# Norm-row transposes issued from the weight-load queue, one root for four staged norm rows, and projections ordered q, k, v, g, u in a hybrid decoder block

### What does this kernel compute?

```python
def rmsnorm(x, gain):
    y = x * rsqrt(mean(x * x, axis=-1) + EPS);  return y * gain

def swiglu(x, w1, w3, w2):                       # D_FF = 2816
    return (silu(x @ w1) * (x @ w3)) @ w2

h = x                                            # (8, 4096, 1024) float32
h = h + 0.5 * swiglu(rmsnorm(h, ffn1_norm), ffn1_w1, ffn1_w3, ffn1_w2)
u = rmsnorm(h, mix_norm)
u_pool, q, k, v, g = split(u @ w_in)             # five parts, 512 columns each
a = pool_mixer(u_pool, pool_w, pool_scale)       # trailing means over 2, 4, 8, 16 tokens
b = retention(q, k, v, g, ret_norm)              # rope on q and k, 4 heads, chunks of 128
h = h + concatenate([a, b]) @ w_out
h = h + 0.5 * swiglu(rmsnorm(h, ffn2_norm), ffn2_w1, ffn2_w3, ffn2_w2)
out = rmsnorm(h, final_norm)
```

### What was edited?

All DMA transposes move from ScalarE's program to SyncE's, at fixed places in the stream of weight loads. In the staged norms the four squares come first, followed by one root over the four columns and one reciprocal over the four columns; the staged squares start two or three units earlier and the staged scalings one or two later. The norm rows of the odd tiles of a first norm are computed beside rows 4 to 7 of the down projection. The input projections run q for all four rows, then k for all four, then v, g, u, and PSUM banks and ring slots are handed on accordingly. At the start, the second tile's rows are normed and transposed before the first unit's silu and the second gate unit.

```diff
# slots of the ring come free part by part
-                return s_proj, i * 20 + (7, 8, 12, 16, 20)[k // 2]
+                return s_proj, i * 20 + 4 * (k // 2) + 4
# TensorE
             def projections(ti):
                 adds = h_before["wo", ti]
                 for c in range(NTT):
-                    if c < 2:
-                        e.wait_ge(s_h, adds - 3 + 2 * c)
-                    else:
-                        e.wait_ge(s_ev, ti * 16 + c - 1)
-                    project(ti, 2 * c, 0, c)
-                    if c < 2:
-                        e.wait_ge(s_h, adds - 2 + 2 * c)
-                    else:
-                        e.wait_ge(s_rkb, ti * 4 + c - 1)
-                    project(ti, 2 * c + 1, 1, c)
+                    e.wait_ge(s_h, adds - 3 + c)
+                    project(ti, c, 0, c)
+                for c in range(NTT):
+                    e.wait_ge(s_ev, ti * 16 + 1 + c)
+                    project(ti, 4 + c, 1, c)
                     if c == 2:
                         qk_transpose(ti, 0)
                 for c in range(NTT):
-                    (the wait alternated between s_ev and s_rkb)
+                    e.wait_ge(s_rkb, ti * 4 + 1 + c)
                     project(ti, 8 + c, 2, c)
...
-                if (f, sub) == (0, 1):
+                if (f, sub) == (1, 0):
                     for tt in range(NTT):
                         tr(1, tt)
# ScalarE: norm() is split; norm1, norm_mix, norm2 call both parts for a single row
+            def root(n, lo, hi):
+                e.wait_ge(s_sq, 4 * n + hi)
+                e.activation(out=rt[:, lo:hi], in_=ssq[:, lo:hi], func=AF.Sqrt,
+                             bias=eps_t[:], scale=1.0 / D).then_inc(s_rt, hi - lo)
...
             for p in range(NP):
                 projections(2 * p)
                 for r, (f, sub) in enumerate(units_of(0)):
                     silu(*cover(2 * p)[:2], f, sub)
                     retention_piece(2 * p, r)
-                    if 16 <= r < 20:
-                        norm_mix(2 * p + 1, r - 16)
-                for tt in range(NTT):
-                    transpose_mix(2 * p + 1, tt)
+                    if 14 <= r < 18:
+                        square_mix(2 * p + 1, r - 14)
+                    if r == 17:
+                        root(norm_no["nm", 2 * p + 1], 0, NTT)
                 projections(2 * p + 1)
                 for r, (f, sub) in enumerate(units_of(1)):
                     silu(*cover(2 * p + 1)[:2], f, sub)
                     retention_piece(2 * p + 1, r)
-                    if 14 <= r < 18:
-                        norm2(2 * p, r - 14)
-                for tt in range(NTT):
-                    transpose_x("n2", 2 * p, tt)
+                    if 11 <= r < 15:
+                        square2(2 * p, r - 11)
+                    if r == 14:
+                        root(norm_no["n2", 2 * p], 0, NTT)
                 for tt in range(NTT):
                     norm2(2 * p + 1, tt)
-                    transpose_x("n2", 2 * p + 1, tt)
                 if p < last:
                     for tt in range(NTT):
                         norm_mix(2 * p + 2, tt)
-                        transpose_mix(2 * p + 2, tt)
# VectorE (one place of three alike)
-                    if 16 <= r < 20:
-                        norm_mix(2 * p + 1, r - 16)
+                    if r == 18:
+                        inverse(norm_no["nm", 2 * p + 1], 0, NTT)
+                    if 18 <= r < 22:
+                        scale_mix(2 * p + 1, r - 18)
# SyncE: transpose_x and transpose_mix come from ScalarE's program unchanged
+            def rows_x(kind, ti):
+                for tt in range(NTT):
+                    transpose_x(kind, ti, tt)
+            def rows_mix(ti):
+                for tt in range(NTT):
+                    transpose_mix(ti, tt)
+            mix_from = {place[(*cover_key(i), F0[1] - 1)] + 11: i + 1 for i in range(0, NT, 2)}
+            part_end = {place[(*cover_key(i), NF - 1)]: i for i in range(1, NT, 2)}
             for n in range(len(stream)):
                 s = n % NS
                 st, i, k = stream[n]
+                if n in mix_from:
+                    rows_mix(mix_from[n])
+                if n - 7 in part_end:
+                    rows_x("n2", part_end[n - 7] - 1)
+                if n - 11 in part_end:
+                    rows_x("n2", part_end[n - 11])
+                if n - 13 in part_end and part_end[n - 13] + 1 < NT:
+                    rows_mix(part_end[n - 13] + 1)
+                if n - 7 == place[("a1", 0, NF - 1)]:
+                    rows_x("n1", 2)
+                    rows_x("n1", 3)
+                if n - 9 == place[("a1", 0, NF - 1)]:
+                    rows_mix(0)
+                for p in range(last - 1):
+                    if n - 7 == place[("a2", p, NF - 1)]:
+                        rows_x("n1", 2 * p + 4)
+                        rows_x("n1", 2 * p + 5)
                 if n >= LAG:
                     store_block(n - LAG)
                 (wait for the slot, then the load of block n)
```

More of the change, by code:

```diff
@@ L177, in cover, with cover_key @@
             return (p + 1, 0, half) if p < last else (last - 1, 1, half)
+        def cover_key(i):
+            p, ff, _ = cover(i)
+            return "a2" if ff else "a1", p
         def unit(p, ff, f, sub):
@@ L593, in scalar_program, with square @@
         def scalar_program(e):
-            def norm(n, src, tt):
+            def square(n, src, tt):
                 i = 4 * n + tt
@@ L603, in norm, with square1 @@
                              accum_out=ssq[:, tt:tt + 1]).then_inc(s_sq, 1)
[L604 to L608, removed]
+            def root(n, lo, hi):
+                e.wait_ge(s_sq, 4 * n + hi)
+                e.activation(out=rt[:, lo:hi], in_=ssq[:, lo:hi], func=AF.Sqrt,
+                             bias=eps_t[:], scale=1.0 / D).then_inc(s_rt, hi - lo)
+            def square1(ti, tt):
                 p, sub = divmod(ti, 2)
@@ L611, in norm1, with square_mix, square2, norm_mix @@
                     e.wait_ge(x_sem[p][4 * sub + tt], 16)
-                    norm(norm_no["n1", ti], hbuf[p][:, 4 * sub + tt, :], tt)
+                    square(norm_no["n1", ti], hbuf[p][:, 4 * sub + tt, :], tt)
                 else:
                     e.wait_ge(xs_sem[tt], 16 * (ti - 3))
-                    norm(norm_no["n1", ti], xs[:, tt, :], tt)
-            def norm_mix(ti, tt):
+                    square(norm_no["n1", ti], xs[:, tt, :], tt)
+            def square_mix(ti, tt):
                 p, sub = divmod(ti, 2)
                 e.wait_ge(s_h, h_down(p, 0, 1, 1, 4 * sub + tt))
-                norm(norm_no["nm", ti], hbuf[p % 2][:, 4 * sub + tt, :], tt)
-            def norm2(ti, tt):
+                square(norm_no["nm", ti], hbuf[p % 2][:, 4 * sub + tt, :], tt)
+            def square2(ti, tt):
                 p, sub = divmod(ti, 2)
                 e.wait_ge(s_h, h_wout(ti, 1, tt))
-                norm(norm_no["n2", ti], hbuf[p % 2][:, 4 * sub + tt, :], tt)
+                square(norm_no["n2", ti], hbuf[p % 2][:, 4 * sub + tt, :], tt)
+            def norm1(ti, tt):
+                square1(ti, tt)
+                root(norm_no["n1", ti], tt, tt + 1)
+            def norm_mix(ti, tt):
+                square_mix(ti, tt)
+                root(norm_no["nm", ti], tt, tt + 1)
+            def norm2(ti, tt):
+                square2(ti, tt)
+                root(norm_no["n2", ti], tt, tt + 1)
             def final_norm(p, row):
@@ L644, in evict_T @@
                              func=AF.Copy).then_inc(s_xTa, 1)
[L646 to L660, removed]
             def silu(p, ff, f, sub):
@@ L670, in take_q @@
                 n = ti * 4 + c
-                e.wait_ge(s_proj, ti * 20 + 2 * c + 1)
+                e.wait_ge(s_proj, ti * 20 + 1 + c)
                 if n >= 2:
                     e.wait_ge(s_rq, n - 1)
-                e.activation(out=qs32[c % 2][:], in_=psum[4 + 2 * (c % 2)][:], func=AF.Copy).then_inc(s_ev, 1)
+                e.activation(out=qs32[c % 2][:], in_=psum[4 + c][:], func=AF.Copy).then_inc(s_ev, 1)
             def take_v(ti, c):
@@ L711, in projections @@
                 take_q(ti, 2)
+                take_q(ti, 3)
                 take_qkT(ti, 0)
-                take_q(ti, 3)
                 take_v(ti, 0)
@@ L800, in scalar_program @@
             evict_T(0, 2)
[L801 to L805, removed]
+            for tt in range(NTT):
+                norm1(1, tt)
             evict_T(1, 0)
@@ L808, in scalar_program @@
             for r, (f, sub) in enumerate(units_of(0)):
-                if r > 0:
-                    silu(0, 0, f, sub)
+                silu(0, 0, f, sub)
                 if r == 3:
@@ L823, in scalar_program @@
                 silu(0, 0, f, sub)
-                if 14 <= r < 18:
-                    norm1(2, r - 14)
+                if 11 <= r < 15:
+                    square1(2, r - 11)
+                if r == 14:
```

(94 more changed lines are left out.)

6 lines of the change are left out of this document (1 added, 5 removed).

### What did one profiled run look like?

One profiled execution on the slowest core, in us unless ns is written; L12 is line 12 of the kernel. 1 busy time (PEld: TensorE's weight loads), 2 busy tenths in 40 slices (PEclk: granted clock), 3 DMA queues, 4 the chain that ended last, 5 costly groups with the idle time before them and its releaser, 6 DMA issues.

```text
span 2439.3 us, 34352 instructions; the slowest of 8 cores (2416.8 to 2439.3 us)
## 1 busy us (share of the span) xinstructions
PE 2323.3 (95%) x11484; PEld 1077.1 (44%) x11484; DVE 860.3 (35%) x1385; ACT 842.8 (35%) x1551; POOL 235.6 (10%) x296
## 2 busy tenths in 40 slices
PE   6998799999899989999989999999999999999998
PEld 3443344444344434445434444444544444444443
DVE  3222533233322263334332237233345234243224
ACT  4104254056210435505521045531543532542012
POOL 1000210120000022012000003002003003000000
PEclk9999899999899999999999999999999999999999
DMA  9978444543765858243352234633244233244222
GB/s 236 237 172 143 78 121 108 127 124 109 181 145 130 210 129 273 77 104 114 116 130 70 87 118 119 221 98 102 92 114 132 80 98 122 70 121 150 76 78 96
DMA packets 176616, 311.42 MB, mean 128 GB/s; under 512 B 102848, under 2 KB 107072, under 8 KB 176448
## 3 DMA queue, kind: packets, MB, share of 16 engines
q1 hardware_dynamic: 67728, 233.34, 27.8%
q0 software_dynamic: 14496, 50.37, 13.1%
q10 hardware_dynamic: 94224, 25.51, 6.4%
HBM read 277.75 MB, written 58.72 MB: 138 GB/s over the span
## 4 chain that ended last, share of the span: by engine, by line
PE 78%; ACT 6%; issue 4%; ACTq 4%; DVE 3%; DMA 3%; POOL 1%; DVEq 0%; SPq 0%; POOLq 0%
PE ps L326 44%; PE ps L341 18%; PE ps L352 9%; PE ps L551 5%; ACT xnb L602 3%; ACTq L651 3%; DVE xnb L888 2%; DMA ring<-wf 1%; ACTq L659 1%; ACT L667 1%; DMA ring<-scr 1%; ACT rt L605 1%; ACT silu L667 1%; DMA h<-x 1%; ACT L605 1%
## 5 line engine op out<-in xcount | busy, mean ns | idle before, releaser
L326 PE MATMUL ps<-xnT,ring 128*128 128x512 bf16 x5632 | 1245.9, 381 | 18.1 <-ACT silu L667 16.0
L326 PEld LDWEIGHTS ps<-xnT,ring 128*128 128x128 bf16 x5632 | 549.6, 98 | 673.5 <-issue 34.7
L341 PE MATMUL ps<-ring,actT 128*128 128x512 bf16 x2816 | 621.1, 382 | 37.4 <-DVE h L940 37.3
L932 DVE TENSOR_TENSOR actT<-silu,ps 128x512 bf16<-128x512 f32 x352 | 240.6, 687 | 888.6 <-PE ps L326 744.3
L667 ACT ACTIVATE silu<-ps 128x512 f32<-128x512 f32 x352 | 208.9, 597 | 725.0 <-PE ps L326 724.1
L341 PEld LDWEIGHTS ps<-ring,actT 128*128 128x128 bf16 x2816 | 276.5, 99 | 379.4 <-issue 55.4
L352 PE MATMUL ps<-ring,xmT 128*128 128x512 bf16 x1280 | 297.7, 387 | 32.3 <-DMA ring<-wf 17.1
L940 DVE SCALAR_TENSOR_TENSOR h<-ps,h 128x512 f32<-128x512 f32 x256 | 174.4, 689 | 299.7 <-PE ps L341 299.7
L352 PEld LDWEIGHTS ps<-ring,xmT 128*128 128x128 bf16 x1280 | 124.0, 99 | 180.4 <-issue 51.3
L602 ACT ACTIVATE xnb<-h 128x1024 bf16<-128x1024 f32 x80 | 84.2, 1052 | 201.2 <-DVE h L940 109.7
L674 ACT ACTIVATE qs<-ps 128x512 f32<-128x512 f32 x32 | 19.1, 596 | 307.6 <-PE ps L352 298.2
(11 more groups left out here) (73 smaller groups left out, 1061.0 us busy)
## 6 DMA issues: line engine op xcount, KB each, us to landing
ring<-scr SPq DMA_DIRECT2D x281, 512.0 KB, 4.1
ring<-wf POOLq DMA_DIRECT2D x95, 512.0 KB, 8.1
scr<-ring SPq DMA_DIRECT2D x80, 512.0 KB, 6.2
h<-x SPq DMA_DIRECT2D x32, 512.0 KB, 9.9
y<-h SPq DMA_DIRECT2D x32, 512.0 KB, 7.1
mix_t<-x SPq DMA_DIRECT2D x16, 512.0 KB, 6.0
gain<-gains ACTq DMA_DIRECT2D x4, 512.0 KB, 10.4
rope<-c_rope SPq DMA_DIRECT2D x8, 256.0 KB, 3.8
```

Source lines behind the costliest of these rows:

```text
L326: r = e.matmul(out=psum[2 * (u % 2) + half][:], lhsT=w[:, half, kc, :], rhs=xnT[:, kc, sub * T:(sub + 1) * T], start=(kc == 0), stop=(kc = ...
L341: r = e.matmul(out=psum[4 + row % 4][:], lhsT=actT[:, f, row * 128:(row + 1) * 128], rhs=w[:, m % 4, :], start=(f == 0), stop=(f == nf - 1))
L932: e.tensor_tensor(out=actT[:, f % FH[0], sub * T:(sub + 1) * T], in0=silu_t[u % 2][:], in1=psum[2 * (u % 2) + 1][:], op=ALU.mult).then_inc ...
```

### What were the times without the change?

| what | value |
|---|---|
| median of 3 runs | 2437.99 us |
| the profiled execution: own time | 2440.8 us |
| the profiled execution: span of the slowest core | 2439.3 us (8 cores: 2416.8 to 2439.3) |
| TensorE matmuls busy | 2323.3 us, 95% of the span |
| ScalarE, VectorE, GpSimd busy | 842.8, 860.3, 235.6 us |
| granted TensorE clock, mean of the slowest core | 0.986 |
| gate and up matmuls (L326) | 5632, 1245.9 us busy, 18.1 us idle before |
| down matmuls (L341) | 2816, 621.1 us busy, 37.4 us idle before |
| projection matmuls (L352) | 1280, 297.7 us busy, 32.3 us idle before |
| ScalarE table loads at L667 and L605 | 81 and 52, 1283 ns each |
| DMA, HBM read and written | 277.75 and 58.72 MB, 138 GB/s over the span |

### Faster or slower?

Faster: a run takes 3.5% less time than it did.

The changed kernel takes 2357.41 us (median of 4 runs, 2351.68 to 2357.77) against 2440.32 us for the kernel before in the same measurement (4 runs, 2437.93 to 2444.31). The ratio is 0.9653, 95% interval 0.9632 to 0.9675: about 83 us less.

What follows compares the result with a forecast made beforehand. TensorE was taken to set the end almost everywhere, its matmuls filling 95% of the span, so only its waits could be won. 27 + 12 + 16 + 5 - 14 = 46 us off 2438 gave 2392 us, range 2372 to 2424 us.

Steps and rivals of the forecast that it cites:

- About 27 us of the 37.3 to go: Down projection: of TensorE's 37.3 us of waits for VectorE's add, about 27 us go with the transposes on SyncE.
- 12 of 16.0 us: Gate matmuls: of 16.0 us of waits for silus, 12 us go, in two long waits where ScalarE comes late from transposes.
- About 5 us of slow clock: TensorE: fewer long stops return about 5 us lost to slow clock.
- 10 and 6 us: Projections, q first for all rows: 10 of 11.5 us on reloaded and 6 of 17.1 us on cast blocks go.
- I count nothing: Shared roots save ScalarE table loads under gate matmuls, where TensorE hardly waits; nothing counted.
- 14 us against it: Costs of 14 us: mixing norm's last transposed row needed sooner, query eviction paced by GpSimd, SyncE's waits amid weight loads.
- The way to a slower time: SyncE: ring loads 3 us late behind each of 22 transpose groups add 66 us, near 2458 us; slower's chance 0.05.

### Why was the prediction wrong in size?

The prediction said faster, by 46 us to 2392 us; measured were 83 us. The direction and the mechanism were right. The step that failed is the price of a stop that is taken away: of 37.3 us of waits for VectorE's adds it counted 27, though all went, and for matmuls that run slowly after a stop it counted 5 us, where the changed kernel gained 19 us beyond its waits.

- **Main cause, confirmed.** In the kernel before, ScalarE's program had, row by row, square, root, transpose. The transpose waits until VectorE has scaled the row, and the next square stands behind it; VectorE then stands for that row's root with finished banks behind it. The two engines moved in lock step at 4.8 to 5.2 us per row, where TensorE finishes a row in 2.16 us. Moving the transposes to SyncE alone made the kernel before faster by 64 us (ratio 0.9737, two executions); putting them back alone in the changed kernel cost 71 us. Changing only their order on ScalarE, with all 88 still issued there, brought 45 us (ratio 0.9817): most of the cost was what stood behind each transpose, not the issuing itself. The Trainium skill (PSUM — Partial Sum Buffer, Engine vs sequencer instructions) says that ScalarE's queue is strictly first in, first out. The trace agrees: in the kernel before, a square starts at 619.01 us, 0.21 us after the end of the issue that began at 617.55 and took 1.25 us.
- **"About 27 us of the 37.3 to go": too small.** All 37.3 us of waits for VectorE's adds went, and the down stages shrank by 45.2 us. The prediction gave no reason for the 10 us that it held back. The move of the transposes alone took away 26.9 us, close to its 27 by luck, and left one wait of 10.4 us. That one is not the lock step: ScalarE's next square had to wait until a transpose of the even tile's rows had landed. It went where the odd tile's norm rows were computed later. The other 8 us are mostly slow matmuls: in four of the seven stages 25 weight loads in all followed the one before by 0.43 us instead of 0.216 us, some 5 us. Stages whose one stop was about 2.5 us lost that stop and nothing more.
- **"12 of 16.0 us" for the silu waits: too small.** The two gate stages with the long waits (7.6 and 5.6 us) shrank by 10.9 and 8.5 us, 19.4 together: 13.2 us of waits, and matmuls behind them spaced 0.43 us instead of 0.216 us. In both, single transposes had held ScalarE for 6.35 and 3.61 us. The other 2.8 us, in six small waits, went with the shared roots: with roots row by row they are back with 3.0 us.
- **"About 5 us of slow clock": the term that missed most.** All listed waits of TensorE fell from 106.7 to 42.5 us, 64.2 us; the span fell by 83.2 us. The other 19 us, the excess of the two points above among them, are rate and small gaps: the mean granted clock rose from 0.986 to 0.995, which over 2356 us is about 21 us, and the weight loads that come 0.40 to 0.46 us after the one before fell from 95 to 34, which is 13 us. The Trainium skill (TensorE: Matmul & The Clock Gate, Part 1) gives 426.7 ns between 512-column matmuls at 1.2 GHz and 215.7 ns at 2.4 GHz; the trace agrees, with 0.43 us and 0.216 us.
- **"10 and 6 us" for the weight blocks in the projections: right in sum by luck, wrong in reason.** The projection stages shrank by 16.4 us. With the order of q and k put back alone they grew by only 8.3 us and the kernel by about 8 us; the move of the transposes alone had shortened them by 7.6 us. The waits for blocks did go, 22.6 of 28.6 us, but the new order brought waits for the transposed rows and for q's evictions, 10.9 us.
- **"I count nothing" for the shared roots: slightly too small.** With roots row by row put back alone the kernel took 2364.8 us, some 7 us more, of which 3.0 us are waits for silus; the rest was not followed up.
- **"14 us against it": partly came, but not from SyncE.** The waits for transposed rows (7.7 us, 7.1 more than before) and for q's evictions (3.2 us) came. SyncE's stream cost nothing that shows: it stood 46.8 and 32.5 us for scaled rows, yet no projection waited for a reloaded block any more.
- **The way to a slower time did not occur.** Ring loads were to come late behind 22 groups of transposes; with the transposes alone moved to SyncE, TensorE's waits for weight blocks were 24.8 us, against 28.6 us before. In the program, ring slots come free in a down projection only with the last row of each half of the output columns, so SyncE has no load to issue while it stands for norm rows; that this is why is argued, not tested. The Trainium skill (DMA: Bandwidth & Descriptors, Issuing engines are not separate DMA queues) says that DMAs of all issuing engines run on the same 16 DMA engines, and that starting them from several engines saves only the sequencer's time, usually little. The traffic is indeed the same, 311.42 and 311.40 MB; but the time saved was not small here, 64 us for 88 issues of 1.25 us, as compute instructions stood behind them.
- **Not in the sum at all:** the odd tile's norm rows beside the later rows of the down projection. With the transposes on SyncE but the rows at their old place that first down stage kept the wait of 10.4 us and took 46.5 us; with the later rows, and roots row by row as before, it took 38.8 us.

Two things stay open. The four transposes behind four norms on ScalarE are slower than the same on SyncE, by 22 us in the changed kernel (2379.7 and 2357.4 us) and by 19 us in the kernel before (2393 and 2374 us). In the latter, 11 us lie in one down stage, where one issue of 12.81 us on ScalarE held up the norm behind it; why single issues take so long, and what the rest is, was not separated. And the parts do not add exactly: 64 (move) + 8 (later rows) + 8 (projection order) + 7 (shared roots) make 87 us by the smaller figures, 83 were measured; the intervals of the experiments' ratios are 8 to 12 us to either side.

### What carries over to other kernels?

When an engine that computes also issues DMAs, look not at what an issue costs but at what its wait holds back: here a transpose of 1.25 us between two squares made VectorE need more than twice TensorE's time for a row, and mere reordering in five loops gave 45 us. Compare the row-to-row time of the slower engine with that of the bottleneck: if it falls to or below it, count the whole wait as gone, and add what long stops cost behind them, here 19 us to 64 us of waits. Look at the longest wait of a group by itself: here, with the lock step gone, 10.4 us stayed until the rows that waited for a buffer, still read by a transpose, were computed later. An order that makes weights less urgent makes something else more urgent, so price what is needed earlier in the same stage.

### What did the runs show of the hardware?

- Issuing a DMA transpose of 128x1024 bf16 took 1.25 us at the median on ScalarE and 1.24 us on SyncE, but single issues took up to 6.96 us in the kernel before and 6.85 us in the changed one. With the transposes behind four norms on ScalarE one took 12.81 us, and with them alone moved to SyncE one took 10.67 us, so long issues come on both engines. The one of 6.35 us on ScalarE stood ahead of the longest wait for a silu.
- From issue to landing such a transpose took 3.0 us at least in every run, and up to 15.8 us in the kernel before and 13.4 us in the changed one.
- The page books these transposes by the issuing engine: queue q10 has 25.51 MB with ScalarE as issuer and 2.43 MB with SyncE, whose queue q1 grew by the same 23.1 MB, from 233.34 to 256.42 MB.
- Long stops cost more than their own time. With 14 waits for the adds (the longest 9.6 us) and two long ones for a silu the mean granted clock was 0.986, and without them it is 0.995; in the 2 us after the stop of 7.62 us it was 0.50.
